# Level mask of a triangular inverse: masked matrix copies on GpSimd and a plain copy on ScalarE, or one masked copy on VectorE

### What is the reference?

```python
def step(S, inp):
    r_t, w_t, k_t, v_t, kk_t, a_t = inp
    s_kk = jnp.einsum('dbhij,dbhj->dbhi', S, kk_t)
    S = S * w_t[..., None, :] - s_kk[..., None] * (kk_t * a_t)[..., None, :] + v_t[..., None] * k_t[..., None, :]
    return S, (jnp.einsum('dbhij,dbhj->dbhi', S, r_t) if emit else None)
state, ys = lax.scan(step, state0, xs)
```

### What was edited?

The ten masked copies of U per job on GpSimd (five levels, two directions) are left out. TensorE multiplies the unmasked U with M, and VectorE applies the level's mask, of the other direction's triangle, while it takes X out of PSUM. The plain copy of X on ScalarE is left out. The waits follow: X's first product waits for VectorE's masked U in place of GpSimd's copy, and the second products wait for VectorE in place of ScalarE. The X masks stand at the head of a level in VectorE's program, so behind the side work of the level before. The copy for level 0 (`j_Um[:, 0]`) stays.

```diff
@@ TensorE, first product of a level
                     for lv in range(1, 6):
                         for d in range(2):
-                            need(pool_done, "um", *jn, lv, d)
+                            need(dve_done, "uq", *jn, d)
                             need(dve_done, "m", *jn, lv - 1, d)
                             for c in range(4):
                                 s = 4 * d + c
-                                ins = pair(bank[3 * d][:, 64 * c:64 * c + 64], j_Um[:, lv, s, :], j_M[:, s, :], dst=1)
+                                ins = pair(bank[3 * d][:, 64 * c:64 * c + 64], j_U[:, s, :], j_M[:, s, :], dst=1)
                             pe_done.done(ins, "x", *jn, lv, d)
@@ TensorE, second products
                         for d in range(2):
-                            need(act_done, "x", *jn, lv, d)
+                            need(dve_done, "x", *jn, lv, d)
                             need(dve_done, "n", *jn, lv - 1, d)
@@ ScalarE
                     for lv in range(1, 6):
-                        for d in range(2):
-                            need(pe_done, "x", *jn, lv, d)
-                            af(j_X[:, 4 * d:4 * d + 4, :], bank[3 * d][:, 0:256].rearrange("p (a b) -> p a b", a=4), ACT.Copy, "x", *jn, lv, d)
@@ VectorE
                     for lv in range(1, 6):
+                        for d in range(2):
+                            need(pe_done, "x", *jn, lv, d)
+                            dv(tt(j_X[:, 4 * d:4 * d + 4, :], bank[3 * d][:, 0:256].rearrange("p (a b) -> p a b", a=4),
+                                  level[:, 2 * lv + 1 - d, :].unsqueeze(1).to_broadcast([P, 4, 64]), ALU.mult), "x", *jn, lv, d, hold=False)
                         for d in range(2):
                             N_, M_ = j_N[:, 4 * d:4 * d + 4, :], j_M[:, 4 * d:4 * d + 4, :]
@@ GpSimd
                     for lv in range(1, 6):
-                        for d in range(2):
-                            need(dve_done, "uq", *jn, d)
-                            if prev is not None:
-                                need(pe_done, "x", *prev, lv, d)
-                            pool_done.done(pool.tensor_tensor(j_Um[:, lv, 4 * d:4 * d + 4, :], j_U[:, 4 * d:4 * d + 4, :],
-                                                              level[:, 2 * lv + d, :].unsqueeze(1).to_broadcast([P, 4, 64]), ALU.mult),
-                                           "um", *jn, lv, d)
```

### Where does the old version spend its time?

The page is one execution under the profiler, slowest core; times in us unless marked ns, Lnnn a source line. Parts: engine busy times, 40 slices in busy tenths (PEclk is TensorE's granted clock), DMA queues, the critical chain, the costliest instruction groups (busy, mean ns, idle before and its releaser), DMA issues.

```text
span 2715.1 us, 71072 instructions
## 1 busy us (share of the span) xinstructions
PE 2503.7 (92%) x33094; PEld 1693.8 (62%) x33094; DVE 879.3 (32%) x1835; ACT 739.2 (27%) x1460; POOL 391.1 (14%) x349
## 2 busy tenths in 40 slices
PE   5998899899899999988689889699999999999998
PEld 3765788766677777766478789535445353544535
DVE  3374677622422223057556654300000001000000
ACT  3335555422322223252556533100000000000000
POOL 1320555200000003342044420000000000000000
PEclk7998999999999999999899999799999999999999
DMA  7432000033144442231000023589989999998995
GB/s 290 155 140 102 4 4 4 22 108 114 62 174 158 183 151 101 107 141 51 16 4 5 4 94 118 233 337 382 369 355 378 361 395 362 382 367 355 376 364 213
DMA packets 41544, 512.07 MB, mean 189 GB/s; under 512 B 4768, under 2 KB 6048, under 8 KB 6304
## 3 DMA queue, kind: packets, MB, share of 16 engines
q1 hardware_dynamic: 39344, 492.88, 46.4%
q10 hardware_dynamic: 1440, 12.54, 1.2%
q0 software_dynamic: 464, 2.10, 0.2%
HBM read 503.31 MB, written 4.19 MB: 187 GB/s over the span
## 4 chain that ended last, share of the span: by engine, by line
PE 86%; DVE 8%; ACT 3%; issue 1%; DMA 1%; POOL 0%; DVEq 0%; ACTq 0%
PE psum L538 85%; ACT work L1138 2%; DMA co<-in_consts 1%; PE psum L1061 1%; DVE hbuf L1595 1%; DVE rstd L1652 1%; PE psum L674 1%; DVE work L1737 1%; DVE work L1765 1%; DVE small L1670 0%; DVE proj L1645 0%; DVE work L1740 0%; DVE work L1823 0%; ACT L1138 0%; DVE work L1748 0%
## 5 line engine op out<-in xcount | busy, mean ns | idle before, releaser
L538 PE MATMUL psum<-work 64*64 64x64 f32 (+4 forms) x12596 | 481.6, 239 | 70.1 <-ACT work L1138 15.5
L538 PEld LDWEIGHTS psum<-work 64*64 64x64 f32 (+4 forms) x12596 | 413.2, 139 | 124.2 <-issue 43.9
L538 PE MATMUL psum<-ring,work 128*32 128x512 f32 (+2 forms) x5568 | 453.2, 482 | 0.0
L538 PE MATMUL psum<-moe_ring,work 128*32 128x256 f32 (+2 forms) x5952 | 432.7, 448 | 0.0
L1138 ACT ACTIVATE work<-psum 128x256 f32<-128x256 f32 (+2 forms) x548 | 216.0, 412 | 718.3 <-PE psum L538 700.1
L538 PEld LDWEIGHTS psum<-ring,work 128*32 128x32 f32 x5568 | 178.4, 110 | 255.5 <-issue 208.8
L538 PEld LDWEIGHTS psum<-moe_ring,work 128*32 128x32 f32 x5952 | 191.8, 110 | 230.0 <-issue 162.8
L538 PE MATMUL psum<-gu_h_hi,gu_w 128*128 128x512 f32 x704 | 220.6, 395 | 12.0 <-ACT gu_h_hi L1138 10.4
L538 PE MATMUL psum<-in_h,in_w 128*128 128x512 f32 (+1 forms) x960 | 213.0, 381 | 19.4 <-ACT in_h L1138 10.6
L538 PEld LDWEIGHTS psum<-in_h,in_w 128*128 128x128 f32 x960 | 170.1, 195 | 58.0 <-issue 12.2
L2020 DVE TENSOR_TENSOR work<-psum,work 128x512 f32<-128x512 f32 (+1 forms) x48 | 27.0, 617 | 463.5 <-PE psum L538 463.5
(11 more groups left out here) (202 smaller groups left out, 2946.1 us busy)
## 6 DMA issues: line engine op xcount, KB each, us to landing
ring<-in_w_exp SPq DMA_DIRECT2D x56, 2048.0 KB, 11.8
moe_ring<-in_w_exp SPq DMA_DIRECT2D x56, 1536.0 KB, 8.5
moe_ring<-in_w_exp SPq DMA_DIRECT2D x40, 2048.0 KB, 11.1
ring<-in_w_exp SPq DMA_DIRECT2D x40, 1536.0 KB, 7.9
ring<-in_w_mod SPq DMA_DIRECT2D x24, 2048.0 KB, 8.2
ring<-in_w_mrg SPq DMA_DIRECT2D x16, 1536.0 KB, 6.5
ring<-in_w_gu SPq DMA_DIRECT2D x11, 2048.0 KB, 8.0
ring<-in_w_in SPq DMA_DIRECT2D x10, 2048.0 KB, 8.3
```

Source lines behind the costliest of these rows:

```text
L538: return pe.matmul(o_, lhsT, rhs, start=start, stop=stop, **kw)
```

### How fast was the old version?

| | before |
|---|---|
| time, median of 3 (us) | 2715.94 (2715.54 to 2717.62) |
| profiled execution, its own time (us) | 2716.94 |
| span of its records (us) | 2715.1 |
| mean granted TensorE clock | 0.966 |
| TensorE matmul busy (us) | 2503.7 (92%) |
| VectorE busy (us) | 879.3 (32%) |
| ScalarE busy (us) | 739.2 (27%) |
| GpSimd busy (us) | 391.1 (14%) |

### What was expected?

TensorE was taken to bound the recurrence, busy 28.4 of 30 us. Ten jobs after an output (34 us) and six others (9 us) made 43 us, set to 40 for a freer ScalarE: 2756 us, range 2730 to 2778.

### Did it help?

New time over old: 1.0094, so slower.

| | before | after |
|---|---|---|
| time, median (us) | 2715.74 (2711.98 to 2717.62) | 2740.67 (2737.81 to 2743.65) |
| ratio to before | | 1.0094 (95% interval 1.0076 to 1.0111) |
| profiled execution, its own time (us) | 2716.94 | 2737.81 |
| span of its records (us) | 2715.1 | 2736.0 |
| VectorE / ScalarE / GpSimd busy (us) | 879.3 / 739.2 / 391.1 | 940.2 / 682.7 / 284.2 |

The account below looks back on a forecast made before the run.

Parts of the forecast that it names:

- X stands behind side work in VectorE's queue: Recurrence, head of a level: X masks wait for the previous level's side work, delaying updates; 3.4 us a job after an output.
- The prices of the levels: Recurrence, job after an output: level 2 0.85 us, level 3 1.3, level 5 about 1.0, levels 1 and 4 together 0.25.
- time that TensorE loses comes back nowhere: Recurrence, 16 jobs: TensorE is the limit, busy 28.4 of 30 us, so its lost time is paid in full.
- one of the other kind: Recurrence, the six jobs not following one with an output: only reciprocal and small pieces, about 1.5 us each, 9 us.
- The GpSimd copies run ahead of their use, so I count nothing for them.: Recurrence, GpSimd: leaving out ten masked copies a job was counted as no gain.
- freer queues: ScalarE and GpSimd, strongest way to the other side: levels start half a microsecond earlier, about 2705 us; no chance given.
- Some comes back from a freer ScalarE: ScalarE, without ten X copies a job: gives some time back, taking the sum from 43 us to 40.

### Why was the prediction right in direction and too high in size?

The prediction was slower, by 40 us, range 2730 to 2778. Measured were 25 us more, 2740.67 us, inside the range. Two terms are used below. A job period is the time from the start of one job to the start of the next; each layer has seven. A stall called issue is idle time of TensorE in which it waited for nothing that the profile shows.

**The main cause, as forecast: X stands behind side work in VectorE's queue.** The prediction said that X, moved from ScalarE to VectorE, would stand behind the side work that closes the level before. With all parts of the change kept and only the X masks put ahead of the side work, the kernel took 0.9982 (0.9972 to 0.9991) of the time before, where the change takes 1.0094. With X moved behind the side work and the GpSimd copies kept, it took 1.0094 too. So the move of X to that place makes the loss. In the trace TensorE waits 23.8 us in layer 0 and 16.6 us in layer 1 for the masks, waits that the kernel before does not have.

**The prices of the levels held.** Forecast were 3.4 us a job behind one with an output: 0.85 in level 2, 1.3 in level 3, 1.0 in level 5 and 0.25 for levels 1 and 4. From one update of M and N to the next the levels grew by 0.71 (3.31 to 4.02), 1.32 (3.22 to 4.54) and 1.21 us (3.13 to 4.34), and levels 1 and 4 by nothing, 3.2 us in all; the job period went from 30.05 to 33.36 us. The mask cost 418 ns, where the forecast had 420 from a masked copy of the same shape.

**The step that was mis-sized: "time that TensorE loses comes back nowhere".** This was read from one stretch of layer 0, where TensorE was busy 28.4 of 30 us, and was applied to all 16 jobs. The forecast's own prices make 38 us for the fourteen job periods (22 in layer 0, 16 in layer 1), and the new wait for the masks is as large there, 37.6 and 37.4 us in two pairs of traces (each kernel was profiled twice). But the periods grew by 23.2 us in the first pair (19.8 in layer 0, 3.4 in layer 1) and by 16.5 us in the second (15.1 and 1.4). The kernel before loses time that the slower kernel does not: in layer 1 it has 11.0 and 14.2 us of stalls called issue, the changed kernel 1.4 and 3.1 us. A job without such a stall does pay the forecast: in layer 1 one behind a job with an output goes from 28.68 to 32.19 us (+3.5), and one of the other kind from 27.84 to 29.26 us (+1.4); the first kind with 2.0 us of stalls before goes from 30.98 to 32.20 us only (+1.2).

Over both layers the stalls fell by 11.8 us in the first pair and 14.2 us in the second. Most of what the forecast had too much is there. The account does not close to the microsecond. All waits of TensorE together grew by 24.9 and 20.6 us in the fourteen periods, more than the periods themselves, and the traced executions are 20.9 and 15.5 us apart where the medians are 25. Why the stalls are fewer is open. It is not the slower pace alone: with the masks ahead of the side work the periods of layer 1 are shorter than before (206.9 against 210.6 us), and the stalls are 4.6 us there. The page before has issue as 1% of its chain and as what ended most of the idle time ahead of the largest group of weight loads (43.9 of 124.2 us), and the prediction did not price it.

**"The GpSimd copies run ahead of their use, so I count nothing for them."** With the masks behind the side work, keeping the copies made no difference that the runs resolve (1.0094 both, with room for some 6 us). With the masks ahead, keeping them cost 0.0056 of the time, some 15 us. By the traces part of that is stall time (7.6 against 4.6 us in layer 1) and part a later update (9.4 against 8.1 us there); what makes the rest was not settled. The prediction named freer queues as the way to the other side, 2705 us. A smaller gain of that kind is there, and it shows clearly only once X stands ahead of the side work.

**"Some comes back from a freer ScalarE"**: 3 us were counted, and no run isolates it.

**Place or load?** Both. Ten extra operations a job on VectorE that nobody waits for, at the same point, made the kernel before slower by 0.70% (0.54 to 0.87), since the updates stand behind them. They were longer than the masks (624 against 418 ns), so this is an upper estimate of what the masks' own load costs at that point. In level 3 of one job, where the extra pair took no longer than a pair of masks, the level took 3.89 us, against 3.22 before and 4.54 with the change: half of the loss is work ahead of the updates, half is the wait for X. With the masks ahead of the side work, level 3 still took 4.17 us, and a job period of layer 0 31.1 us against 30.05 before and 33.36 with the change. So ahead of the side work the same load costs a third, because TensorE gets its X and works while VectorE does the side work.

### What carries over to other kernels?

Before an operation on the path moves to an engine with idle time, read what stands ahead of it in that engine's program: the engine's mean load (22 of 30 us here) says nothing of the 2 us of side work in front of it. Put the operation that another engine waits for first, and the side work in the shadow of what it releases. And do not read from one stretch that lost time comes back nowhere: where the trace before shows idle time of the bottleneck that no wait explains, as in layer 1 here, jobs with it can lose less than jobs without (1.2 against 3.5 us).

### What did the hardware show that was not expected?

- TensorE's stalls of the kind called issue, 0.2 to 1.2 us each, come at fixed places of its program. Counted in recorded matmuls and weight loads, they stand in layer 1 of the kernel before at 25844, 26097 and 26350, then at 27365, 27618, 27871, 28124 and 28377, so 253 apart, in the first trace. The second trace has them at seven of these eight, and so has the kernel with the ten extra VectorE operations a job. The page's row of the instruction queue q8 has 260 packets of 4.26 MB together, 16.4 KB each; TensorE's 66188 matmuls and weight loads are 255 to such a packet. The Trainium skill, "Runtime: NRT & Kernel Launch", section "Instruction fetch mechanics", states that instructions are refilled in blocks of 16 KiB, 256 instructions; the packet size and the spacing agree. It calls the cost of crossing a block mostly hidden; if these stalls are such crossings, 11 to 14 us in some 210 us of layer 1 are not hidden here. That the refill is the cause is argued from the spacing; no run tried it.
- Two operations of 128x256 on VectorE with both inputs in SBUF took 0.76 us when GpSimd was idle and 1.83 us while it ran its own. The masks out of PSUM, placed ahead of the side work, took 423 ns each both with the GpSimd copies and without. The Trainium skill, "SBUF — State Buffer", section "SBUF: two separate sides", states that an operation of VectorE with two SBUF inputs and one of GpSimd that reads SBUF exclude each other at a shared port; the two durations agree.
